# The low part of every third FFN weight unit by an accumulating GpSimd DMA

## The diff under test

Every third unit of each FFN (11 of 33, 22 in all; 14 are gate/up and 8 down units) is treated otherwise. ScalarE writes `hi`, waits for it, and writes `lo = -hi`. GpSimd then issues a DMA that adds the weights from HBM to `lo`, in two parts for a gate/up unit and one for a down unit. VectorE leaves these units out. TensorE waits for the DMA's own semaphore for them, and for VectorE's count for the others. The load into `raw` stays.

```diff
+        ADDED = [u for u0 in (U_FFN0, U_FFN1) for u in range(u0 + 2, u0 + 2 * FFN_BLOCKS + len(DOWN_ROWS), 3)]
+        ADDED_AT = {}
+        for u in ADDED:
+            src = SRC[u][0]
+            ADDED_AT[u] = sum(16 * (2 if isinstance(SRC[w][0], list) else 1) for w in ADDED if w <= u and w % RING == u % RING)
+
+        def wait_lo(eng, u):
+            if u in ADDED_AT:
+                eng.wait_ge(S(f"lo_added{u % RING}"), ADDED_AT[u])
+            else:
+                eng.wait_ge(lo_ready, sum(w not in ADDED_AT for w in range(u + 1)))
...
+            def add_weights(w):
+                pool.wait_ge(S("minus_hi"), ADDED.index(w) + 1)
+                src, n = SRC[w]
+                srcs = src if isinstance(src, list) else [src]
+                dst = lo[w % RING][:, 0:n].rearrange("p (t g n) -> p t g n", t=srcs[0].shape[1], g=len(srcs))
+                for g, part in enumerate(srcs):
+                    pool.dma_start(dst[:, :, g, :], part, accum_op=ALU.add).then_inc(S(f"lo_added{w % RING}"), 16)
+
             for u in range(-1, UNITS):
+                if u + 3 in ADDED_AT:
+                    add_weights(u + 3)
                 for step in PLAN[u]:
...
                     act.wait_ge(raw_landed[v % RING], LANDED[v])
                     f(hi[v % RING][:, 0:n], raw[v % RING][:, 0:n]).then_inc(hi_ready, 1)
+                    if v in ADDED_AT:
+                        act.wait_ge(hi_ready, v + 1)
+                        f(lo[v % RING][:, 0:n], hi[v % RING][:, 0:n].bitcast(F), scale=-1.0).then_inc(S("minus_hi"), 1)
                     split_at[0] += 1
...
                     w = split_at[0]
                     n = SRC[w][1]
+                    if w in ADDED_AT:
+                        split_at[0] += 1
+                        continue
                     dve.wait_ge(hi_ready, w + 1)
...
             def col_products(u, a, half, t, width, act_hi, act_lo):

                 s = u % RING
-                pe.wait_ge(lo_ready, u + 1)
+                wait_lo(pe, u)
...
             def row_products(u, a, kt0, t, first, final, act_hi, act_lo):

                 s = u % RING
-                pe.wait_ge(lo_ready, u + 1)
+                wait_lo(pe, u)
```

## The program it belongs to

```python
def _swiglu(h, w_gate_up, w_down):
    g, u = jnp.split(h @ w_gate_up, 2, axis=-1)
    return (jax.nn.silu(g) * u) @ w_down
...
    for i in range(DEPTH):
        ...
        x = x + mix
        x = x + _swiglu(_rmsnorm(x, ffn_norm_g[i]), ffn_w_gate_up[i], ffn_w_down[i])
```

## The kernel as it stood

| | |
|---|---|
| median of 3 runs | 815.68 us (815.61 to 817.04) |
| span of the profiled execution | 813.9 us |
| TensorE matmul busy | 804.6 us (99%) |
| VectorE busy | 541.0 us (66%) |
| ScalarE busy | 437.1 us (54%) |
| GpSimd busy | 67.1 us (8%) |
| VectorE `lo` (line 899), 130 times | 295.0 us |
| ScalarE `hi` (line 602), 130 times | 245.0 us |
| granted TensorE clock after the first 60 us | 1.00 |
| DMA share, 300 to 400 us | 0.58, 188 GB/s |

### Its profile

One profiled execution on the slowest core, in us unless ns is written; L12 is line 12 of the kernel. 1 busy time (PEld: TensorE's weight loads), 2 busy tenths in 40 slices (PEclk: granted clock), 3 DMA queues, 4 the chain that ended last, 5 costly groups with the idle time before them and its releaser, 6 DMA issues.

```text
span 813.9 us, 9750 instructions
## 1 busy us (share of the span) xinstructions
PE 804.6 (99%) x3858; PEld 673.4 (83%) x3858; DVE 541.0 (66%) x744; ACT 437.1 (54%) x518; POOL 67.1 (8%) x80
## 2 busy tenths in 40 slices
PE   8999999999999999999999999999999999999998
PEld 7788888888888888888888888888888888888886
DVE  5778889997758655555347878578667655554442
ACT  5667775466536544444326576667653744445330
POOL 4000013540000000000000000113330000000000
PEclk9999999999999999999999999999999999999999
DMA  6755466453446656555555544443444556564551
GB/s 192 284 162 186 138 221 214 150 169 108 157 154 206 189 174 205 172 189 184 182 204 168 194 155 157 154 155 104 155 156 155 179 184 198 169 202 170 192 207 52
DMA packets 85260, 141.38 MB, mean 174 GB/s; under 512 B 3374, under 2 KB 50640, under 8 KB 85216
## 3 DMA queue, kind: packets, MB, share of 16 engines
q1 hardware_dynamic: 84224, 139.60, 51.9%
q10 hardware_dynamic: 608, 1.06, 0.3%
q0 software_dynamic: 384, 0.11, 0.1%
HBM read 139.68 MB, written 1.07 MB: 173 GB/s over the span
## 4 chain that ended last, share of the span: by engine, by line
PE 80%; DVE 12%; ACT 4%; issue 2%; DMA 1%; SPq 0%; DVEq 0%; ACTq 0%
PE acc L1182 24%; PE acc L1184 24%; PE acc L1183 24%; DVE lo L899 4%; PE bank L1179 4%; DVE zs L980 2%; DMA raw<-in_ssd_w_in 1%; ACT hi L602 1%; DVE seg L1000 1%; DVE seg L1008 1%; PE bank L1374 1%; PE bank L1352 1%; DVE hg L1000 1%; ACT zs L602 1%; PE bank L1364 1%
## 5 line engine op out<-in xcount | busy, mean ns | idle before, releaser
L899 DVE TENSOR_TENSOR lo<-raw,hi 128x2048 fp32r<-128x2048 f32 (+1 forms) x130 | 295.0, 2275 | 135.7 <-ACT hi L602 135.6
L602 ACT ACTIVATE hi<-raw 128x2048 fp32r<-128x2048 f32 (+1 forms) x130 | 245.0, 1886 | 68.8 <-DMA raw<-in_ffn_w_down 47.2
L1182 PE MATMUL acc<-lo,aT_hi 128*128 128x512 f32 (+1 forms) x672 | 264.6, 394 | 4.3 <-DVE lo L899 3.4
L1184 PE MATMUL acc<-hi,aT_lo 128*128 128x512 f32 (+1 forms) x672 | 259.6, 386 | 0.0
L1183 PE MATMUL acc<-hi,aT_hi 128*128 128x512 f32 (+1 forms) x672 | 259.1, 386 | 0.0
L1182 PEld LDWEIGHTS acc<-lo,aT_hi 128*128 128x128 f32 x672 | 126.7, 189 | 28.8 <-DVE lo L899 2.0
L1184 PEld LDWEIGHTS acc<-hi,aT_lo 128*128 128x128 f32 x672 | 126.5, 188 | 25.8
L1183 PEld LDWEIGHTS acc<-hi,aT_hi 128*128 128x128 f32 x672 | 126.7, 189 | 24.0
L1182 PE MATMUL acc<-lo,uT_hi 128*128 128x512 f32 x176 | 68.7, 391 | 0.0
L1184 PE MATMUL acc<-hi,uT_lo 128*128 128x512 f32 x176 | 68.5, 389 | 0.0
L1183 PE MATMUL acc<-hi,uT_hi 128*128 128x512 f32 x176 | 68.5, 389 | 0.0
(11 more groups left out here) (200 smaller groups left out, 868.2 us busy)
## 6 DMA issues: line engine op xcount, KB each, us to landing
raw<-in_ffn_w_gate_up SPq DMA_DIRECT2D x88, 512.0 KB, 4.7
raw<-in_ffn_w_down SPq DMA_DIRECT2D x22, 1024.0 KB, 4.8
raw<-in_sb_w_in SPq DMA_DIRECT2D x20, 1024.0 KB, 5.0
raw<-in_ssd_w_in SPq DMA_DIRECT2D x16, 1024.0 KB, 5.2
raw<-in_mem_w_kv SPq DMA_DIRECT2D x8, 1024.0 KB, 4.9
raw<-in_ssd_w_out SPq DMA_DIRECT2D x8, 1024.0 KB, 4.8
raw<-in_sb_w_out SPq DMA_DIRECT2D x8, 1024.0 KB, 4.8
seg<-cs_rows SPq DMA_DIRECT2D x6, 384.0 KB, 4.8
```

The costliest lines, as they stand in the source:

```text
L602: return nc.scalar.activation(out_, in_, func, **k)
L899: v.tensor_tensor(lo[w % RING][:, 0:n], raw[w % RING][:, 0:n], hi[w % RING][:, 0:n].bitcast(F), ALU.subtract).then_inc(lo_ready, 1)
L1182: mm(ps, stat_hi, mov_lo, start=first, stop=False)
L1184: return mm(ps, stat_lo, mov_hi, start=False, stop=last)
```

## Measured

New time over old: 1.2045, so slower.

The kernel took 983.18 us (median; 982.51 to 983.89) against 815.96 us of the kernel before: ratio 1.2045, 95% interval 1.2029 to 1.2061. That is 167 us slower, where 55 were forecast.

What follows compares the result with a forecast made beforehand. TensorE, busy 99% of the span, was taken to bound the kernel; stalls of 45 us (14 gate/up units) and 18 us (8 down units), with some given back, made about 55 us: 870 us predicted, range 818 to 935.

Steps and rivals of the forecast that it cites:

- the subtraction taken from VectorE is worth nothing: VectorE: its 22 subtractions of 2.29 us (50 us) lie off the path; at best a few of 3.4 us come back.
- the 7 us or so that the forecast took off as given back: Whole kernel: of stalls of 45 and 18 us, some is given back, at stage borders too, leaving about 55 us.
- an add has 6.8 us before TensorE misses it: Gate/up stage: ScalarE's second pass ends at about 325.5, TensorE starts on the unit at 332.30, so the add has 6.8 us.
- one steady unit for all 14: Gate/up stage: 6.8 us in hand, read from one unit, gives each of 14 units a 3.2 us stall, 45 us.
- The add's time, put at 10 us from an estimate of 10.5: GpSimd's add: 5.1 us for a tiny transfer plus 2.7 us of data taken twice, about 10.5 us; stalls reckoned at 10.
- an overlap that no row showed: GpSimd's add: a second issue and the raw loads beside it add time, overlap takes some off; neither was given a size.
- the forecast 2.2: Down stage: with adds at 10 us, each of the 8 units stalls TensorE 2.2 us, 18 us in all.
- the forecast 7.8: Down stage: the second pass ends at 392.3 and TensorE wants the unit near 400.1, leaving 7.8 us for the add.
- it would come out at about 814 us with adds landing within 6.8 us: Whole kernel: then all hides behind TensorE, stage borders gain freed VectorE time, about 814 us; chance of faster 0.09.
- stalls don't compound: FFN stages: stalls stay separate, since affected units are three apart and the ring is four deep.

## Afterwards

### Why the prediction was wrong

**The main cause of the outcome** is that in a gate/up unit the accumulating DMA has landed 13.6 us after ScalarE's second pass (13.3 us after GpSimd's first issue), while TensorE wants the low part 7.0 us after that pass. TensorE waited 120.8 us for the 22 adds, and ran 45.3 us longer on the same matmuls, at the lower clock behind those waits; together 166 of the 167 us. The forecast had 55 us: it put the add's landing at 10 us and the clock at nothing. With the DMAs left out and ScalarE's extra pass kept, the kernel took 818.1 us; with the same transfers but no addition 875.6 us; with a quarter of the added bytes 836.0 us; with a quarter of the bytes of the FFN's raw loads 909.5 us (one execution).

**That the subtraction taken from VectorE is worth nothing: right.** TensorE bounds the kernel and had waited only 3.4 us for VectorE. VectorE's busy time fell by 49 us, and TensorE's waits for it did not shrink (4.0 us). So the 7 us or so that the forecast took off as given back (from 62 to 55) did not come.

**That an add has 6.8 us before TensorE misses it: right for 12 of the 14 gate/up units.** In the trace after it is 7.0 us in the unit looked at, and these twelve waited (100.5 - 11.0 - 11.1) / 12 = 6.5 us. The other two, the first added unit of each FFN, waited 11 us:

```profile
253.09 1.92 ACT L625 ACTIVATE lo<-hi 128x2048 fp32r<-128x2048 f32 x1
268.85 0.80 PE L1211 MATMUL acc<-lo,aT_hi 128*128 128x512 f32 x1 [10.97 <-DMA lo<-in_ffn_w_gate_up]
```

There, right behind the stage border, ScalarE's second pass ended at 255.0 and TensorE wanted the unit at 257.9: 2.9 us in hand. The forecast took one steady unit for all 14; that missed 9 us.

**The add's time, put at 10 us from an estimate of 10.5: too small, and the step that failed for the waits.** It was a tiny GpSimd transfer's 5.1 us plus a load's 2.7 us of data taken twice. No row shows the 2.7: the DMA share of 0.58 at 188 GB/s that the page before has for 300 to 400 us makes 3.2 us for such a unit. Three things were mis-sized:

- The data. The packets of a unit's add took 6.4 us of all 16 engines, against 4.1 us by the same copy without the addition, 1.6 times as much, and 3.2 us by a SyncE load of the same size before (51.9% of 813.9 us for 139.6 MB, so 3.0 us a MB, and 1.05 MB a unit). That a second read of the destination makes the difference is argued, not shown: the profile counts the same packets and bytes with the addition and without it.
- The neighbours. With the raw loads of the FFNs cut to a quarter, a transfer of half a gate/up unit landed in 8.1 us instead of 10.6, and the kernel took 909.5 us: 74 us less. The forecast named them and then let them cancel against an overlap that no row showed. An estimate from these times: three units, one of them with an add, ask 3 x 3.2 + 6.4 = 16.0 us of all DMA engines, and TensorE at the pace of before used three units in 3 x 24 x 0.227 = 16.3 us, so the change left the DMA engines next to no slack.
- The two parts of a gate/up unit. GpSimd takes 1.3 to 1.9 us to issue an accumulating transfer of 512 KB, against 0.75 without the addition and 0.5 to 0.7 for the tiny transfers of the kernel before, so the second part starts late. The forecast's 10 us was for one transfer.

For the 12 steady gate/up units this is 6.5 us of wait instead of 3.2. The 8 down units, with one transfer each, waited 20.3 / 8 = 2.5 us on average against the forecast 2.2. That near agreement is partly luck: two did not wait, the others waited 2.0 to 5.3 us, and the first of each FFN had about 7 us in hand and not the forecast 7.8.

The Trainium skill, in "Collectives: The Full Stack", section "The bandwidth ceiling: the fold count and why AG ≠ RS ≠ AR", says of the addition in a ring reduce-scatter between cores that it is slow because it needs two source reads, and puts it at half the rate of a copy. The traces of this case, with an addition in one core, agree in that adding is slower; here the ratio of DMA time was 1.6, and not 2. The Trainium skill, in "DMA: Bandwidth & Descriptors", section "Anatomy of one DMA — SWDGE (gpsimd) path", fits a GpSimd transfer with 2.0 us plus its bytes over 436 GB/s, which would be an estimated 4.4 us for 1 MB; here a plain one of 1 MB landed in 5.5 us beside other loads, and an adding one in 10.4.

**What a wait does to TensorE's clock: left out, 45 us.** The forecast counted a wait at its length. In the trace after the granted clock went from 1.00 to 0.76 and 0.51 in and behind a 6.6 us wait, and some twelve matmuls of 512 columns then started 0.43 us apart instead of 0.23. Behind waits of 2.0 to 2.4 us in the down stage it was some eight, though the clock had stood at 1.00 through the wait. Over 20 waits that is 45.3 / 20 = 2.3 us each. With 24 full matmuls put into each gate/up wait the clock held at 12 of the 14, and the kernel took 957.0 us, 26 us less, though the adds landed no sooner (10.9 and 11.5 us against 10.6 and 10.4). This was the other failed step. It makes 45 of the 112 us that the forecast missed; the waits, 121 us where 62 were counted, make 58, and the rest is nearly all the 7 us that weren't given back.

**That it would come out at about 814 us with adds landing within 6.8 us: the condition never came near, and it would not have been enough.** With a quarter of the added bytes a transfer landed in 3.8 to 5.7 us, and 10 of the 12 steady gate/up units and all down units stopped waiting. The kernel still took 20 us more than before, mostly because the first added unit of each FFN, with 2.9 us in hand, waited 4.2 to 4.7 us and ran at the lower clock behind it.

**That stalls don't compound: right.** The waits of the steady units lie between 5.6 and 7.7 us and don't build up; in the second FFN they are, in order, 7.3, 5.6, 6.4, 5.8, 6.4 and 7.5 us. ScalarE's extra pass alone, with the DMAs left out, cost 2.4 us, which the forecast had at nothing.

What isn't settled is how the 60 us that the same transfers without the addition still cost divide between the software queue, its issue and the second megabyte itself: a plain copy into the same place by SyncE's queue wasn't tried. Nor is it settled what in the addition takes the DMA engines the other 2.3 us a unit.

### What to carry to other kernels

Before work is moved from an idle-enough engine to a DMA, compare the DMA's time to land, under the load that runs beside it, with the time between its start and its consumer; engine time that isn't on the critical path buys nothing, and an accumulating transfer took 1.6 times the DMA time of a plain one here, on top of the second read of the weights from HBM (162.75 MB read in all against 139.68). Add up the DMA time that a stage will ask for as well: here it came out near all there was. Price a wait of TensorE at its length plus what the lower clock costs behind it, here another 45.3 / 120.8 = 0.38 of it. Take the time in hand from the worst unit of a stage as well, which is the first, and not from a steady one.

### What the runs showed of the hardware

- The packets of 1 MB accumulated from HBM into SBUF took 6.4 us of all 16 DMA engines, with full raw loads beside it and with a quarter of them; the plain GpSimd copy took 4.1.
- GpSimd's issue of a 512 KB accumulating transfer took 1.56 us on average, the plain one 0.75.
- A wait of 6.6 us took the granted clock to the 1.2 GHz level (0.51), and it came back 5.3 us after TensorE had restarted. Through a wait of 2.43 us it stood at 1.00 and fell after the restart (0.71 on average over the next 5.9 us); behind one of 2.2 us in the run with plain copies it stayed 1.00. After 5.0 us of matmuls on 64x64 of the array, with 2.5 us of idle time behind them, it fell too (0.50); after 5.7 us of full matmuls and 0.8 us idle it stayed at 1.00.
